# Seven of eight experts leave their rows in memory, and each token fetches its two (decoder trunk with top-2-of-8 experts, one core)

## The chip, the core and the metric

The kernel runs on one core of a Trainium2 chip. The metric is the device time of one execution in microseconds. Before the change it is 1618.49 us, the median of three runs (1618.39 to 1618.80).

## What is computed

A two-layer decoder trunk on 256 tokens of 1024 channels, in float32. The first layer (a state-space mixer and a dense SwiGLU) and the attention of the second lie ahead of everything discussed here. The change is in the last sub-layer, the experts:

```python
def moe_swiglu(h, w_router, b_router, w1, w3, w2):
    ...
    logits = jnp.dot(t, w_router).astype(jnp.float32) + b_router.astype(jnp.float32)
    top_v, top_e = lax.top_k(logits, MOE_TOPK)
    top_w = jax.nn.softmax(top_v, axis=-1)
    ...
    def expert_block(args):
        xb, e = args
        return jnp.dot(jax.nn.silu(jnp.dot(xb, w1[e])) * jnp.dot(xb, w3[e]), w2[e])

    yb = lax.map(expert_block, (xin, blk_e)).reshape(total, D)
    out = jnp.zeros((N + 1, D), t.dtype).at[row_tok].add(
        (yb.astype(jnp.float32) * row_w[:, None]).astype(t.dtype))
```

Each of the 256 tokens goes to two of eight experts. An expert has w1 and w3 of 1024 x 3584 and w2 of 3584 x 1024. What the two experts give is weighted and summed per token; a norm and the residual follow.

## The kernel before

Each engine has a program of its own, written out by hand, and semaphores tie them together: SyncE (SP) issues the loads of weights, ScalarE (ACT), VectorE (DVE), TensorE (PE) and GpSimd (POOL).

**Weights.** An expert's weights come in 42 pieces of 1 MB (`ORDER`, line 88): per unit of 512 hidden channels two of w1, two of w3 and two of w2 (of the unit before). SP loads them (line 457) into a ring of 7 buffers, `raw`; a buffer is free when DVE has split its piece. float32 is multiplied as three products of rounded halves: ACT writes the high half of a piece (`make_high`, line 584), DVE the low one (`make_low`, line 1066), and PE does twelve matmuls of 512 columns with each piece and block (lines 1420 to 1422). There are three buffers of halves (`SPLIT`), so ACT may begin on piece n when PE is done with piece n-3 (the semaphore `used`).

**One expert.** Rows are taken in blocks of 128. An expert with at most 128 tokens has one block, another two; each engine reads the expert's count and branches (`by_blocks`, line 297). `begin` does the first unit's gate matmuls (w1), `rest` its up matmuls (w3) and then, in a loop over the units, gate, up and down (w2). The products of w2 add up in PSUM banks 4 to 7 over the whole expert, and have to leave them before the next expert's down matmuls begin there: PE writes zeros to these banks ahead of the loop (line 1846).

**Gathering.** `row_indices` (lines 1804 and 1324) finds the tokens of an expert: PE multiplies one-hot rows (`onehot`) with token numbers (eight instructions, line 1809), DVE turns the sums into indices (line 1328), and POOL fetches the rows by indirect DMA (line 530) out of `token_rows`, one expert ahead. PE transposes them at the end of the expert before (`gather_half`, line 1799).

**Combining.** When an expert is done, ACT copies its rows from PSUM as `y_high` (line 883), DVE writes the remainder `y_low` (line 1359). PE transposes the expert's 0/1 matrix of places (`turn_placed`, line 1880), which ACT copies out as `placedT` (line 887). `combine` (line 1884) then multiplies it with both halves of the rows, so that each row lands at its token (line 1895), and DVE's `add_up` (line 1372) adds the four quarters, weighted, to `acc`. The next expert's up matmuls wait for the row index (line 1840), and PE's zeros for `add_up` (line 1843).

**Order on PE between two experts i and i+1.** At the end of `rest(i)`: transposes of the last hidden unit, `gather_half(i + 1, 0, ...)`, `turn_placed(i)`, and the last two pieces of w2. Then `begin(i + 1)`, the gate matmuls of two pieces; then `combine(i)`, which holds `row_indices(i + 2)` ahead of its matmuls; then `rest(i + 1)`, the up matmuls of two pieces, the zeros and the loop. On ACT the copies of `y_high` and `placedT` stand behind the high half of the third piece of expert i+1 and ahead of that of the fourth; on DVE `y_low`, `row_indices` and `add_up` stand about the same places of the low halves.

Of the kernel before, what the change touches and what calls it, by code (L numbers as in the profile page):

```python
# [7 lines left out]
F32 = mybir.dt.float32  # L8
# [7 lines left out]
P = 128  # L16
# [121 lines left out]
def trunk(nc, a, out):  # L138

    ctx = ExitStack()  # L140
    with ctx:
# [24 lines left out]
        row_index = sb("row_index", [P, BLOCKS], U32)  # L166
        mask = sb("mask", [P, P])
# [117 lines left out]
        token_rows = nc.dram_tensor("token_rows", (S, D), F32, kind="Internal").ap()  # L285
        xg_full = view(attn, 2048, NT, D)
# [179 lines left out]
        def _(pool):  # L466
# [42 lines left out]
            def gain(buf, name, row, after, count=NT):  # L509
# [10 lines left out]
                           allow_small_or_imprecise_dtypes=True).then_inc(sem("token_ids"), 1)  # L520
# [5 lines left out]
            pool.wait_ge(sem("rows_out"), 16)  # L526
            for e in range(1, E):
                pool.wait_ge(sem("index_ready"), e)
                for b in range(BLOCKS):
                    nc.gpsimd.indirect_dma_start(  # L530
                        out=rows_of[:, b, :], out_offset=None, in_=token_rows,
                        in_offset=bass.IndirectOffsetOnAxis(ap=row_index[:, b:b + 1], axis=0))\
                        .then_inc(sem("rows_in"), 16)
# [3 lines left out]
        def _(act):  # L537
# [335 lines left out]
            def rest(i, blocks, last=False):  # L873
# [6 lines left out]
                used(MOE0 + PER_EXPERT - 1, i)  # L880
                for half in range(2):
# [4 lines left out]
                act.wait_ge(sem("placed_T"), i + 1)  # L886
# [12 lines left out]
            act.wait_ge(sem("routed"), 1)  # L899
            by_blocks(act, 0, begin)  # L900
# [5 lines left out]
            for t in range(NT):  # L906
                act.wait_ge(sem("added"), E * 4 + 2 * (t + 1))
# [5 lines left out]
        def _(dve):  # L913
# [318 lines left out]
            dve.sem_inc(sem("added"), 4)  # L1232
# [103 lines left out]
            def begin(i, blocks):  # L1336
# [6 lines left out]
                if i >= 1:  # L1343
                    walk.upto(MOE0 + FIRST_UP + 1)
                    row_indices(i + 1)
                    add_up(i - 1)
                swiglu(i * STEPS + FFN_STEPS, i, walk, ORDER, MOE0, UNITS, blocks, range(1))

            def rest(i, blocks, last=False):
                walk = expert_pieces(make_low, i, FIRST_UP + SPLIT)  # L1350
                swiglu(i * STEPS + FFN_STEPS, i, walk, ORDER, MOE0, UNITS, blocks, range(1, UNITS + 1))
                if not last:
                    low_of_block(0, i + 1)
                    walk.upto(MOE0 + PER_EXPERT + SPLIT)
                for half in range(2):
                    dve.wait_ge(sem("y_high"), 2 * i + half + 1)
# [6 lines left out]
            def add_up(i, order=(0, 2, 1, 3), at=0):  # L1363

                for k, q in enumerate(order, at):
                    dve.wait_ge(sem("combined"), i * 4 + k + 1)
                    dst = acc[:, q // 2, (q % 2) * BK:(q % 2 + 1) * BK]
                    weight = wgt[:, q // 2, i:i + 1]
                    if i == 0:
                        TS(dst, ps[:, 4 + q, :], weight, None, ALU.mult).then_inc(sem("added"), 1)  # L1370
# [560 lines left out]
```

## Time and profile before

| | |
|---|---|
| median of three runs | 1618.49 us |
| profiled execution | 1619.28 us, span 1617.2 us, mean granted clock 0.993 |
| PE busy | 1533.8 us, 95% of the span |
| DVE busy | 1220.1 us, 75% |
| ACT busy | 998.0 us, 62% |
| POOL busy | 26.0 us, 2% |
| moved by DMA | 432.80 MB, mean 268 GB/s |

Times in rows are microseconds from the start of the span, unless marked ns. Busy time is that of instructions on an engine; PEld is PE's loading of the stationary operand, which overlaps its matmuls. Matmuls are pipelined and their ends are modelled, so the distance from one start to the next tells more than a duration. L1895 is line 1895 of the kernel before. In square brackets stands how long the engine was idle ahead of an instruction, and what ended that.

### The profile page before, as it was taken

To read this page: it belongs to the slowest core of one execution; us is meant where nothing else is said; L and a number is where in the kernel's file an instruction comes from. 1 tells how busy PE (TensorE), PEld (TensorE's weight loads), DVE (VectorE), ACT (ScalarE), POOL (GpSimd) and SP (SyncE) were. 2 spreads that over 40 slices of the span, in tenths; PEclk is the share of its full clock that TensorE was granted. 3 is DMA by queue.
4 is the path that set the end of the run, shared out by engine and by line. 5 is a ranking of instruction groups with operands and counts; after the bars stand their busy time and mean duration, and the time that the engine had idled before them with its cause. 6 is when DMAs were issued, how large, how long until landed. Compare 5 with 4: busy or idle time off the path is not lost.

```text
span 1617.2 us, 21028 instructions
## 1 busy us (share of the span) xinstructions
PE 1533.8 (95%) x7968; PEld 1269.4 (78%) x7969; DVE 1220.1 (75%) x1070; ACT 998.0 (62%) x890; POOL 26.0 (2%) x68
## 2 busy tenths in 40 slices
PE   1779899999999999999999999999999999999997
PEld 1658788878888888888888888888888888888885
DVE  8984555557655444457889889889888889888886
ACT  7444545456653444445776777777777776777774
POOL 1000000000000000000000000000000000000000
PEclk9989999999999999999999999999999999999999
DMA  5158455654444555557999999999999999999992
GB/s 128 34 170 304 152 182 180 204 182 154 148 142 157 182 182 185 194 193 246 379 369 347 380 371 347 363 389 349 370 374 350 366 377 362 362 380 331 364 375 81
DMA packets 191767, 432.80 MB, mean 268 GB/s; under 512 B 14256, under 2 KB 19504, under 8 KB 191536
## 3 DMA queue, kind: packets, MB, share of 16 engines
q1 hardware_dynamic: 188688, 420.94, 74.2%
q0 software_dynamic: 3008, 11.01, 1.8%
q8 instruction: 32, 0.52, 0.1%
q14 instruction: 39, 0.32, 0.1%
HBM read 426.16 MB, written 2.10 MB: 265 GB/s over the span
## 4 chain that ended last, share of the span: by engine, by line
PE 88%; DVE 6%; ACT 4%; issue 1%; DMA 1%; SPq 1%; ACTq 0%; DVEq 0%
PE ps L1420 27%; PE ps L1422 27%; PE ps L1421 27%; PE ps L1452 2%; ACT high L584 1%; PE ps L1895 1%; DVE low L1066 1%; DVE s_prod L1024 1%; ACT high L587 1%; SPq L400 1%; DMA raw<-in_s_w_glu 1%; DVE s_ca L1030 1%; DVE s_wint L1029 0%; DVE s_ca L1028 0%; DVE low L1070 0%
## 5 line engine op out<-in xcount | busy, mean ns | idle before, releaser
L1066 DVE TENSOR_TENSOR low<-raw,high 128x2048 fp32r<-128x2048 f32 x359 | 820.4, 2291 | 217.3 <-ACT high L584 215.6
L584 ACT ACTIVATE high<-raw 128x2048 fp32r<-128x2048 f32 x359 | 688.2, 1917 | 295.9 <-PE ps L1422 277.6
L1420 PE MATMUL ps<-high,xT_hi 128*128 128x512 f32 x1376 | 544.6, 396 | 10.2 <-issue 3.1
L1422 PE MATMUL ps<-high,xT_lo 128*128 128x512 f32 x1376 | 537.7, 391 | 0.0
L1421 PE MATMUL ps<-low,xT_hi 128*128 128x512 f32 x1376 | 536.9, 390 | 0.0
L1420 PEld LDWEIGHTS ps<-high,xT_hi 128*128 128x128 f32 x1376 | 259.2, 188 | 66.6 <-issue 8.2
L1422 PEld LDWEIGHTS ps<-high,xT_lo 128*128 128x128 f32 x1376 | 258.9, 188 | 54.9
L1421 PEld LDWEIGHTS ps<-low,xT_hi 128*128 128x128 f32 x1376 | 259.5, 189 | 51.8
L1420 PE MATMUL ps<-high,hidT_hi 128*128 128x512 f32 x592 | 231.3, 391 | 5.5 <-DVE hidT_lo L1091 5.5
L1422 PE MATMUL ps<-high,hidT_lo 128*128 128x512 f32 x592 | 230.4, 389 | 0.0
L1421 PE MATMUL ps<-low,hidT_hi 128*128 128x512 f32 x592 | 230.4, 389 | 0.0
L1420 PEld LDWEIGHTS ps<-high,hidT_hi 128*128 128x128 f32 x592 | 111.1, 188 | 30.4 <-DVE low L1066 5.0
L1422 PEld LDWEIGHTS ps<-high,hidT_lo 128*128 128x128 f32 x592 | 111.1, 188 | 23.2
L1421 PEld LDWEIGHTS ps<-low,hidT_hi 128*128 128x128 f32 x592 | 111.1, 188 | 22.8
L1070 DVE SCALAR_TENSOR_TENSOR low<-raw,gcol,high 128x512 fp32r<-128x512 f32 x104 | 71.1, 747 | 65.7 <-ACT high L587 65.5
L626 ACT ACTIVATE hidT_hi<-ps 128x512 fp32r<-128x512 f32 (+1 forms) x75 | 43.1, 592 | 117.6 <-PE ps L1452 117.6
L587 ACT ACTIVATE high<-raw,gcol 128x512 fp32r<-128x512 f32 x104 | 66.4, 714 | 32.4 <-PE ps L1422 32.4
L1091 DVE TENSOR_TENSOR hidT_lo<-ps,hidT_hi 128x512 fp32r<-128x512 f32 (+1 forms) x75 | 49.8, 678 | 28.5 <-ACT hidT_hi L626 28.5
L636 ACT ACTIVATE late<-ps 128x512 f32<-128x512 f32 x63 | 37.0, 599 | 36.2 <-PE ps L1422 21.7
L1107 DVE TENSOR_TENSOR late<-late,ps 128x512 f32<-128x512 f32 x63 | 42.4, 682 | 8.0 <-PE ps L1422 8.0
L1452 PE MATMUL ps<-ident,late 128*128 128x128 f32 x296 | 42.3, 272 | 0.0
L1452 PEld LDWEIGHTS ps<-ident,late 128*128 128x128 f32 x296 | 36.1, 141 | 7.8
(305 smaller groups left out, 808.5 us busy)
## 6 DMA issues: line engine op xcount, KB each, us to landing
raw<-in_moe_w SPq DMA_DIRECT2D x336, 1024.0 KB, 6.4
raw<-in_ffn_w SPq DMA_DIRECT2D x31, 1024.0 KB, 5.1
raw<-in_s_w_glu SPq DMA_DIRECT2D x8, 1024.0 KB, 10.7
raw<-in_w_kv SPq DMA_DIRECT2D x8, 1024.0 KB, 5.0
raw<-in_w_q SPq DMA_DIRECT2D x4, 1024.0 KB, 5.1
raw<-in_w_o SPq DMA_DIRECT2D x4, 1024.0 KB, 5.0
s_bc<-in_bc SPq DMA_DIRECT2D x1, 2048.0 KB, 11.4
raw<-in_ffn_w SPq DMA_DIRECT2D x4, 512.0 KB, 4.6
```

The costliest lines, as they stand in the source:

```text
L584: last = nc.scalar.activation(high[:, n % SPLIT, :], raw[:, n % RING, :], ACT.Copy)
L587: last = nc.scalar.activation(piece(high[:, n % SPLIT, :], n)[:, f, :], piece(raw[:, n % RING, :], n)[:, f, :], ACT.Copy, scale=factors[:, ...
L626: nc.scalar.activation(hidT_hi[:, b, 0:m, :], ps[:, 2 + b, 0:m * P] .rearrange("p (m s) -> p m s", m=m), ACT.Copy)\
L636: nc.scalar.activation(gate_sb[b][:, 0:w], ps[:, b, 0:w], ACT.Silu, scale=rstd[:, b:b + 1] if scaled else 1.0)\
L1066: last = TT(low[:, n % SPLIT, :], raw[:, n % RING, :], high[:, n % SPLIT, :].bitcast(F32), ALU.subtract)
L1070: last = STT(out=piece(low[:, n % SPLIT, :], n)[:, f, :], in0=piece(raw[:, n % RING, :], n)[:, f, :], scalar=factors[:, f:f + 1], in1=piec ...
L1091: TT(hidT_lo[:, b, 0:m, :], ps[:, 2 + b, 0:m * P].rearrange("p (m s) -> p m s", m=m), hidT_hi[:, b, 0:m, :].bitcast(F32), ALU.subtract).th ...
L1107: ins = TT(hid[b][:, 0:w], gate_sb[b][:, 0:w], up3, ALU.mult)
L1420: mm(out, left[0], right[0], start=first, stop=False)
L1421: mm(out, left[0], right[1], start=False, stop=False)
L1422: return mm(out, left[1], right[0], start=False, stop=last)
L1452: last = nc.tensor.transpose(ps[:, 2 + b, f * P:(f + 1) * P], hid[b][:, f * P:(f + 1) * P], ident[:])
```

## The change

The rows of experts 0 to 6 are no longer combined on PE. ACT copies them in one piece per block from PSUM to `y_full` and stores them from its own DMA queue to a tensor in memory, `expert_rows`, which has 256 rows for each of the seven experts. POOL first fills the second 128 rows of each with some finite data (seven stores). DVE works out, in expert 0, at which row of `expert_rows` each token's two results will stand, and with which weight (`picks`); a choice that falls on expert 7 gets the weight 0. When expert 6 is stored, POOL fetches each token's two rows by four indirect DMAs, and DVE weights and adds them in the middle of expert 7 (`add_picked`). Only expert 7 is still combined on PE. `turn_placed` and the matrix of places are for expert 7 alone; `row_indices` moves to the end of `rest`, on PE ahead of the last two pieces of w2 where the expert has one block, behind them where it has two. PE's zeros wait for ACT's copy and no longer for `add_up`.

```diff
@@ -283,6 +286,8 @@
         xg = [xg_hi, xg_lo]
         rows_of = xg_lo[:].bitcast(F32)
         token_rows = nc.dram_tensor("token_rows", (S, D), F32, kind="Internal").ap()
+        expert_rows = nc.dram_tensor("expert_rows", ((E - 1) * BLOCKS * P, D), F32, kind="Internal").ap()
+        y_full, second_rows = acc, xg_hi[:].bitcast(F32)
         xg_full = view(attn, 2048, NT, D)
         y_rows = [y_high, y_low]
 
...
@@ -517,19 +522,32 @@
             gain(gain_a, "gain_4_in", a["norms"][1, 3:4, :], "added_2")
 
             nc.gpsimd.iota(token_id[:], [[P, NT]], base=1, channel_multiplier=1,
-                           allow_small_or_imprecise_dtypes=True).then_inc(sem("token_ids"), 1)
+                           allow_small_or_imprecise_dtypes=True).then_inc(sem("masks_ready"), 1)
 
 
             pool.wait_ge(sem("xg_full"), NT)
             pool.wait_ge(sem("routed"), 1)
             nc.gpsimd.dma_start(token_rows.rearrange("(t p) d -> p t d", p=P), xg_full).then_inc(sem("rows_out"), 16)
-            pool.wait_ge(sem("rows_out"), 16)
+            for e in range(E - 1):
+                nc.gpsimd.dma_start(expert_rows[(BLOCKS * e + 1) * P:BLOCKS * (e + 1) * P, :], xg_full[:, 1, :])\
+                    .then_inc(sem("rows_out"), 16)
+            pool.wait_ge(sem("rows_out"), 16 * E)
             for e in range(1, E):
                 pool.wait_ge(sem("index_ready"), e)
+                if e >= 2:
+                    pool.wait_ge(sem("gathered_1"), e - 1)
                 for b in range(BLOCKS):
                     nc.gpsimd.indirect_dma_start(
                         out=rows_of[:, b, :], out_offset=None, in_=token_rows,
                         in_offset=bass.IndirectOffsetOnAxis(ap=row_index[:, b:b + 1], axis=0))\
+                        .then_inc(sem("rows_in"), 16)
+            pool.wait_ge(sem("picks_ready"), 1)
+            pool.wait_ge(sem("y_stored"), 16 * (E - 1))
+            for c, dst in enumerate((acc, second_rows)):
+                for t in range(NT):
+                    nc.gpsimd.indirect_dma_start(
+                        out=dst[:, t, :], out_offset=None, in_=expert_rows,
+                        in_offset=bass.IndirectOffsetOnAxis(ap=pick_index[:, c * NT + t:c * NT + t + 1], axis=0))\
                         .then_inc(sem("rows_in"), 16)
 
 
...
@@ -878,12 +896,24 @@
                     high_of_first_block(i + 1)
                     walk.upto(MOE0 + PER_EXPERT + SPLIT)
                 used(MOE0 + PER_EXPERT - 1, i)
+                if i >= 1:
+                    act.wait_ge(sem("y_stored"), 16 * i)
+                if not last:
+                    for b in range(blocks):
+                        done = nc.scalar.activation(y_full[:, b, :], product_rows(4 + 2 * b), ACT.Copy)
+                    done.then_inc(sem("rows_copied"), 1)
+                    act.wait_ge(sem("rows_copied"), i + 2)
+                    act.wait_ge(sem("rows_out"), 16 * E)
+                    rows = expert_rows[i * BLOCKS * P:(i * BLOCKS + blocks) * P, :]
+                    nc.scalar.dma_start(rows.rearrange("(b p) d -> p b d", p=P), y_full[:, 0:blocks, :])\
+                        .then_inc(sem("y_stored"), 16)
+                    return
                 for half in range(2):
                     for b in range(blocks):
                         done = nc.scalar.activation(y_rows[0][:, b, half * BK:(half + 1) * BK],
                                                     ps[:, 4 + 2 * b + half, :], ACT.Copy)
                     done.then_inc(sem("y_high"), 1)
-                act.wait_ge(sem("placed_T"), i + 1)
+                act.wait_ge(sem("placed_T"), 1)
                 nc.scalar.activation(placedT[:], ps[:, 3, :].rearrange("p (t s) -> p t s", t=BLOCKS), ACT.Copy)\
                     .then_inc(sem("placedT_ready"), 1)
 
...
@@ -1342,35 +1372,59 @@
                 walk = expert_pieces(make_low, i, SPLIT)
                 if i >= 1:
                     walk.upto(MOE0 + FIRST_UP + 1)
-                    row_indices(i + 1)
-                    add_up(i - 1)
                 swiglu(i * STEPS + FFN_STEPS, i, walk, ORDER, MOE0, UNITS, blocks, range(1))
 
             def rest(i, blocks, last=False):
                 walk = expert_pieces(make_low, i, FIRST_UP + SPLIT)
-                swiglu(i * STEPS + FFN_STEPS, i, walk, ORDER, MOE0, UNITS, blocks, range(1, UNITS + 1))
+                base, half_way = i * STEPS + FFN_STEPS, UNITS // 2 + 1
+                swiglu(base, i, walk, ORDER, MOE0, UNITS, blocks, range(1, half_way))
+                if last:
+                    add_picked()
+                swiglu(base, i, walk, ORDER, MOE0, UNITS, blocks, range(half_way, UNITS + 1))
                 if not last:
                     low_of_block(0, i + 1)
                     walk.upto(MOE0 + PER_EXPERT + SPLIT)
+                    row_indices(i + 2)
+                    return
                 for half in range(2):
-                    dve.wait_ge(sem("y_high"), 2 * i + half + 1)
+                    dve.wait_ge(sem("y_high"), half + 1)
                     for b in range(blocks):
                         cols = slice(half * BK, (half + 1) * BK)
                         done = TT(y_rows[1][:, b, cols], ps[:, 4 + 2 * b + half, :], y_rows[0][:, b, cols].bitcast(F32),
                                   ALU.subtract)
                     done.then_inc(sem("y_rows"), 1)
 
-            def add_up(i, order=(0, 2, 1, 3), at=0):
-
+            def picks():
+
+                chain(STT(out=lg, in0=iota_e, scalar=float(BLOCKS * P), in1=slot[:, :, 0:E],
+                          op0=ALU.mult, op1=ALU.add))
+                for c, oh in enumerate((oh1, oh2)):
+                    chain(TT(cand, oh, lg, ALU.mult))
+                    chain(nc.vector.tensor_reduce(pick_at[:, c, :], cand[:, :, 0:E - 1], axis=AX_X, op=ALU.add))
+                    chain(TT(cand, oh, wgt[:, :, 0:E], ALU.mult))
+                    chain(nc.vector.tensor_reduce(pick_weight[:, c, :], cand[:, :, 0:E - 1], axis=AX_X, op=ALU.add))
+                nc.vector.tensor_copy(pick_index[:], pick_at[:].rearrange("p c t -> p (c t)"))\
+                    .then_inc(sem("picks_ready"), 1)
+
+            def add_picked():
+
+                dve.wait_ge(sem("rows_in"), 16 * (BLOCKS * (E - 1) + 2 * NT))
+                for t in range(NT):
+                    TS(acc[:, t, :], acc[:, t, :], pick_weight[:, 0, t:t + 1], None, ALU.mult)\
+                        .then_inc(sem("picks_added"), 1)
+                for t in range(NT):
+                    dve.wait_ge(sem("picks_added"), t + 1)
+                    STT(out=acc[:, t, :], in0=second_rows[:, t, :], scalar=pick_weight[:, 1, t:t + 1],
+                        in1=acc[:, t, :], op0=ALU.mult, op1=ALU.add).then_inc(sem("picks_added"), 1)
+
+            def add_up(i, order, at=0):
+
+                dve.wait_ge(sem("picks_added"), 2 * NT)
                 for k, q in enumerate(order, at):
-                    dve.wait_ge(sem("combined"), i * 4 + k + 1)
+                    dve.wait_ge(sem("combined"), k + 1)
                     dst = acc[:, q // 2, (q % 2) * BK:(q % 2 + 1) * BK]
-                    weight = wgt[:, q // 2, i:i + 1]
-                    if i == 0:
-                        TS(dst, ps[:, 4 + q, :], weight, None, ALU.mult).then_inc(sem("added"), 1)
-                    else:
-                        STT(out=dst, in0=ps[:, 4 + q, :], scalar=weight, in1=dst, op0=ALU.mult, op1=ALU.add)\
-                            .then_inc(sem("added"), 1)
+                    STT(out=dst, in0=ps[:, 4 + q, :], scalar=wgt[:, q // 2, i:i + 1], in1=dst,
+                        op0=ALU.mult, op1=ALU.add).then_inc(sem("added"), 1)
 
             one_hots(0)
             nc.vector.tensor_copy(count[:, 0:E], ps[:, 7, 0:E]).then_inc(sem("routed"), 1)
...
@@ -1387,26 +1441,26 @@
                 TT(xTe[1][at], by_block(ps, half), xTe[0][at].bitcast(F32), ALU.subtract)\
                     .then_inc(sem("first_xT"), 1)
             pieces.upto(MOE0 + SPLIT)
-            placed_one_hots(0)
             dve.wait_ge(sem("routed"), 1)
             one_hots(1)
             row_indices(1)
             by_blocks(dve, 0, begin)
             one_hots(2)
+            placed_one_hots(E - 1)
+            picks()
             for i in range(E - 1):
                 by_blocks(dve, i, rest)
                 by_blocks(dve, i + 1, begin)
-                placed_one_hots(i + 1)
                 if i + 3 <= E:
                     one_hots(i + 3)
             by_blocks(dve, E - 1, lambda i, blocks: rest(i, blocks, last=True))
             dve.wait_ge(sem("gain_4_in"), 16)
             add_up(E - 1, (0, 1))
-            dve.wait_ge(sem("added"), E * 4 + 2)
+            dve.wait_ge(sem("added"), 2)
             times_gain(0, mix_rows[0], gain_a)
             add_up(E - 1, (2, 3), 2)
             add_to_x(0, 3 * NT, "x_final")
-            dve.wait_ge(sem("added"), E * 4 + 4)
+            dve.wait_ge(sem("added"), 4)
             times_gain(1, mix_rows[1], gain_a)
             add_to_x(1, 3 * NT, "x_final")
 
...
@@ -1818,7 +1872,7 @@
 
                 if blocks == BLOCKS:
                     gather_half(i, 1, 0)
-                    pe.wait_ge(sem("placedT_ready"), i)
+                    pe.wait_ge(sem("index_ready"), i + 1)
                     gather_half(i, 1, 1)
                     pe.wait_ge(sem("xTe_ready_1"), i)
                 else:
...
@@ -1840,7 +1894,7 @@
                 pe.wait_ge(sem("index_ready"), i + 1)
                 for k in range(2):
                     up_half(ups, token_block, MOE0 + 2 + k, k, i)
-                pe.wait_ge(sem("added"), i * 4 + 4)
+                pe.wait_ge(sem("rows_copied"), i + 1)
                 for b in range(blocks):
                     for half in range(2):
                         mm(ps[:, 4 + 2 * b + half, :], zeros[:].broadcast_to([1, P]), zeros[:].broadcast_to([1, BK]),
...
@@ -1864,32 +1918,34 @@
                 else:
                     gather_half(i + 1, 0, 0)
                     gather_half(i + 1, 0, 1)
-                if blocks == 1:
-                    turn_placed(i)
+                if blocks == 1 and last:
+                    turn_placed()
+                elif blocks == 1:
+                    row_indices(i + 2)
                 pe.wait_ge(sem("hidT_ready"), after(base, UNITS - 1, blocks - 1, blocks))
                 for k in range(2):
                     down_half(end - 2 + k, k, blocks, False, k == 1, i)
-                if blocks == BLOCKS:
-                    turn_placed(i)
-
-            def turn_placed(i):
-
-                pe.wait_ge(sem("placed_ready"), NT * i + NT)
+                if blocks == BLOCKS and last:
+                    turn_placed()
+                elif blocks == BLOCKS:
+                    row_indices(i + 2)
+
+            def turn_placed():
+
+                pe.wait_ge(sem("placed_ready"), NT)
                 for b in range(BLOCKS):
                     for t in range(NT):
                         turned = nc.tensor.transpose(ps[:, 3, b * S + t * P:b * S + (t + 1) * P],
                                                      placed[:, t, b * P:(b + 1) * P], ident[:])
                 turned.then_inc(sem("placed_T"), 1)
 
-            def combine(i, blocks, order=(0, 2, 1, 3), fill=0, last_one=False):
-
-                keep_busy(0, fill)
-                pe.wait_ge(sem("placedT_ready"), i + 1)
-                if not last_one:
-                    row_indices(i + 2)
-                for q in order:
+            def combine(i, blocks):
+
+                keep_busy(0, 4)
+                pe.wait_ge(sem("placedT_ready"), 1)
+                for q in range(4):
                     t, half = q // 2, q % 2
-                    pe.wait_ge(sem("y_rows"), 2 * i + half + 1)
+                    pe.wait_ge(sem("y_rows"), half + 1)
                     for b in range(blocks):
                         for part in range(2):
                             last = mm(ps[:, 4 + q, :], placedT[:, b, t * P:(t + 1) * P],
...
@@ -1900,14 +1956,13 @@
             pe.wait_ge(sem("zeros_set"), 1)
             pe.wait_ge(sem("routed"), 1)
             by_blocks(pe, 0, begin_first)
-            pe.wait_ge(sem("token_ids"), 1)
+            pe.wait_ge(sem("masks_ready"), 4)
             row_indices(1)
             with pe.Fori(0, E - 1) as i:
                 by_blocks(pe, i, rest)
                 by_blocks(pe, i + 1, begin)
-                by_blocks(pe, i, combine)
             by_blocks(pe, E - 1, lambda i, blocks: rest(i, blocks, last=True))
-            by_blocks(pe, E - 1, lambda i, blocks: combine(i, blocks, range(4), 4, True))
+            by_blocks(pe, E - 1, combine)
 
 
 # ---- launch: one core; arrays laid out, in the types that they come in ----
```

## Rows read from the trace of the kernel before

**Rows 1.** Page, busy time, share of the span and instructions of each engine
```profile
PE 1533.8 (95%) x7968; PEld 1269.4 (78%) x7969; DVE 1220.1 (75%) x1070; ACT 998.0 (62%) x890; POOL 26.0 (2%) x68
```

**Rows 2.** Windows: PE, PEld, DVE, ACT, POOL busy; granted clock, DMA share, GB/s
```profile
871.00:995.00 124.00, 123.39 (x566) 101.71 (x565) 110.34 (x70) 90.30 (x61) 2.28 (x3) 1.00 1.01 366
900.00:920.00 20.00, 20.00 (x92) 16.57 (x91) 17.42 (x10) 15.02 (x12) 0.00 (x0) 1.00 1.01 378
```

**Rows 3.** Waits from 860 to 1590 us: us in total, times, longest us
```profile
ACT high L584 <- PE ps L1422: 125.8, 160, 2.8
...
PEld ps L1420 <- DVE low L1066: 5.1, 10, 0.8
```

**Rows 4.** Waits of SP's queue from 860 to 1590 us
```profile
SPq L457 <- DVE low L1066: 578.4, 245, 4.4
```

**Rows 5.** Line 1328: ns min/median/max, first and last start us
```profile
L1328 DVE TENSOR_SCALAR row_index<-ps x8: 150/154/160, 508.6 to 1487.7; 128x2 uint32<-128x2 f32 x8
```

**Rows 6.** Timeline, hand-over from expert 1 to 2: start us, us, engine, line
```profile
865.04 1.07 ACT L883 ACTIVATE y_high<-ps 128x512 fp32r<-128x512 f32 x2
...
866.47 1.93 ACT L584 ACTIVATE high<-raw 128x2048 fp32r<-128x2048 f32 x1
...
868.40 0.94 PE L1809 MATMUL ps<-token_id,onehot 128*128 128x1 f32 x8
868.57 2.28 DVE L1066 TENSOR_TENSOR low<-raw,high 128x2048 fp32r<-128x2048 f32 x1
868.65 0.60 ACT L636 ACTIVATE late<-ps 128x512 f32<-128x512 f32 x1 [0.26 <-PE ps L1422]
...
869.49 1.92 ACT L584 ACTIVATE high<-raw 128x2048 fp32r<-128x2048 f32 x1 [0.24 <-issue]
...
870.77 0.15 DVE L1328 TENSOR_SCALAR row_index<-ps 128x2 uint32<-128x2 f32 x1
...
871.15 0.39 PE L1420 MATMUL ps<-high,xT_hi 128*128 128x512 f32 x1
```

**Rows 7.** Timeline, last unit of expert 1
```profile
856.17 0.60 PE L1880 MATMUL ps<-ident,placed 128*128 128x128 f32 x4
856.37 1.02 ACT L859 ACTIVATE xT_hi<-ps 128x1024 fp32r<-128x1024 f32 x1 [0.23 <-PE ps L1799]
856.55 0.68 DVE L1091 TENSOR_TENSOR hidT_lo<-ps,hidT_hi 128x512 fp32r<-128x512 f32 x1
...
857.37 0.49 PE L1420 MATMUL ps<-high,hidT_hi 128*128 128x512 f32 x1 [0.60 <-DVE hidT_lo L1091]
```

**Rows 8.** Timeline, hand-over from expert 0 to 1
```profile
743.21 0.95 PE L1809 MATMUL ps<-token_id,onehot 128*128 128x1 f32 x8
...
747.79 0.39 PE L1420 MATMUL ps<-high,xT_hi 128*128 128x512 f32 x1
```

**Rows 9.** Lines 457 and 530: issues of weights, their landing, and indirect fetches
```profile
L457 SPq DMA_DIRECT2D raw<-in_moe_w x336: 372/373/397, 411.4 to 1577.8; - x168
...
DMA to landing us min/median/max: 4.7/6.4/9.1
...
L530 POOL DMA_INDIRECT xg_lo<-token_rows,row_index x14: 935/939/1950, 509.9 to 1366.0; - x14
```

**Rows 10.** DVE's groups by line and form: busy us, mean ns of one
```profile
L1250 DVE TENSOR_SCALAR mix<-mix,attn 128x256 f32<-128x256 f32 x8 | 2.8, 348 | 0.0
...
L1286 DVE SCALAR_TENSOR_TENSOR attn<-x,rstd,gain_b 128x1024 f32<-128x1024 f32 x2 | 2.5, 1280 | 0.0
...
L1249 DVE TENSOR_SCALAR mix<-mix,attn 128x128 f32<-128x128 f32 x8 | 2.3, 286 | 0.3
```

**Rows 11.** Timeline in the middle of expert 7
```profile
1541.73 2.29 DVE L1066 TENSOR_TENSOR low<-raw,high 128x2048 fp32r<-128x2048 f32 x1
...
1544.19 0.39 PE L1420 MATMUL ps<-high,hidT_hi 128*128 128x512 f32 x1
...
1544.87 0.39 PE L1420 MATMUL ps<-high,xT_hi 128*128 128x512 f32 x1
```

More of the change, by code:

```diff
@@ L166, in trunk @@
         row_index = sb("row_index", [P, BLOCKS], U32)
+        pick_at = sb("pick_at", [P, 2, NT])
+        pick_weight = sb("pick_weight", [P, 2, NT])
+        pick_index = sb("pick_index", [P, 2 * NT], U32)
         mask = sb("mask", [P, P])
@@ L899, in _ @@
             act.wait_ge(sem("routed"), 1)
+            act.sem_inc(sem("rows_copied"), 1)
             by_blocks(act, 0, begin)
@@ L906, in _ @@
             for t in range(NT):
-                act.wait_ge(sem("added"), E * 4 + 2 * (t + 1))
+                act.wait_ge(sem("added"), 2 * (t + 1))
                 square_of(mix_rows[t], t, junk_late)
@@ L1231, in _ @@
             chain(nc.vector.memset(count[:, E:E + 1], 0))
-            dve.sem_inc(sem("added"), 4)
             pieces.upto(Q0 + SPLIT)
```

## The prediction, made before the changed kernel was run

> **What bounds the kernel now.** I read the page's busy list, then the windows by stage, the waits, the hand-overs between experts on the timeline, and last the DMA rows.
>
> TensorE (PE) is busy 95% of the span [rows 1], and in the stage of one expert 123.39 of 124 us at the full granted clock (1.00, 2.4 GHz) [rows 2]. A busy PE is not yet the bound, so the waits decide: from 860 to 1590 us ScalarE (ACT) waits 125.8 us for PE to give weight buffers back, while PE's weight loads wait only 5.1 us for VectorE (DVE) [rows 3]. The queue that loads the weights waits 578.4 us for buffers to come free [rows 4]: its ring is full, so transfers are early. PE issues without a gap and the others follow. What is taken from PE's program shortens the time, unless the next one in line cannot follow.
>
> Expert 0 has two blocks of rows, experts 1 to 7 have one (the combine runs 16 matmuls after expert 0 and 8 after each other). An expert of one block takes (1487.7 - 870.77) / 5 = 123.4 us, from one index conversion to the next [rows 5, 6].
>
> **What it removes on PE.** At each hand-over PE ends the next expert's gate matmuls, runs eight index sums, then the combine, and starts the up matmuls only when DVE has written the row index. From 1 to 2 the sums start at 868.40 and the ups at 871.15 [rows 6]: 2.75 us. With the change the combine is gone, the index sums stand ahead of the last two down pieces, and the index was written one expert earlier. There, PE now runs four transposes of `placed` at 856.17 and then waits 0.60 us until 857.37 for DVE's `hidT_lo`, which runs from 856.55 for 0.68 us, to 857.23 [rows 7]. The transposes go and the sums (0.94 us by their row [rows 6]) take their place: 856.17 + 0.94 = 857.11, still before 857.23. So the removed transposes give nothing and the moved sums cost nothing; cover is that wait, and without it they would cost 0.4 us. Gain: 2.75 us at each of the six hand-overs of a one-block expert, 16.5 us. From 0 to 1 the sums start at 743.21 and the ups at 747.79 [rows 8]: 4.58 us. There the sums move to the end of the down pieces, where no wait covers them: 0.94 us, less 0.60 for the transposes that leave [rows 7], so about 0.4. Gain 4.58 - 0.4 = 4.2 us. Together 20.7 us.
>
> **What is late next: ACT.** The up matmuls' second piece needs the fourth split of the expert. Before, ACT copies `y_high` from 865.04, then `placedT`, and starts that split at 866.47; it ends at 868.40, DVE's half starts at 868.57 and takes 2.28 us [rows 6], so the piece is ready at 870.85. With the change PE wants it at 868.40 + 2.73 (twelve matmuls at a pitch of (1544.87 - 1544.19) / 3 = 0.227 us [rows 11]) = 871.13: 0.28 us of room. ACT's program changes there. It copies 1024 columns (1.02 us, the like copy [rows 7]), waits for its own copy to end, issues the store, and only then meets the branch on the token count. No ACT-issued transfer is in the trace. SyncE's issue takes 0.37 us, and GpSimd's indirect one 0.94 us [rows 9]. ACT's sequencer now runs ahead through the branch while the copies work; behind a wait it cannot. The nearest row for that is the next branch: Silu starts at 868.65, the next split at 869.49, 0.84 us later, though Silu itself lasts 0.60. So: 865.04 + 1.02 + 0.1 (the wait, an estimate) + 0.37 + 0.84 = 867.37 in place of 866.47, 0.90 late, less 0.28 of room: PE stalls about 0.65 us per hand-over. Bounds: 0, where issue and branch hide, and 1.5 us, with 0.94 for the issue and a little more at the branch. I take 0.65, as the SyncE row is the nearest in kind; seven times, 4.5 us. Behind the waiting ACT stand that split and the next Silu; DVE and then PE wait for them. The wait for the store of the expert before, 120 us old, costs nothing (landing takes 9.1 us at most [rows 9]).
>
> **What it adds on DVE.** At the hand-over DVE loses `y_low`, the index wait and four accumulations; it was not late there, so that gives nothing. In the last expert, half way, it gets two multiplications and two multiply-adds of 1024 columns in one go. A multiplication of 256 columns takes 348 ns, of 128 columns 286: 0.348 + 768 x 0.00048 = 0.72 us for 1024. A multiply-add of 1024 takes 1.28 [rows 10]. Sum 2 x 0.72 + 2 x 1.28 = 4.0, pitch somewhat shorter: 3.9 us. They stand ahead of the low half of the next gate piece, which runs from 1541.73 to 1544.02 and which PE wants at 1544.87 [rows 11]. Room 0.85, less some 0.15 us of signalling: PE stalls 3.9 - 0.7 = 3.2 us, once; later pieces regain their lead, since ACT and PE wait as well. Bounds: 1.8 us if the four overlap better, 4.5 if their waits are exposed.
>
> **Elsewhere.** GpSimd issues seven further stores (0.5 MB each) early in expert 0, and the index of the first gather waits for them; expert 1 needs those rows some 230 us later. The ten small operations for the picks lie in expert 0, where a piece lasts PE twice as long. The four indirect fetches wait on GpSimd behind the last gather and the last store, some 45 us ahead of DVE's use. All at nothing; the cover is that distance, and a fetch that came late would stop DVE, then PE, by what it is late.
>
> **Sum.** -20.7 + 4.5 + 3.2 = -13.0 us. The profiled execution lasted 1619.28 us (span 1617.2), 0.8 above the median of 1618.49; from the median the forecast is 1605.5 us.
>
> **Rivals.**
> 1. ACT's store hides: issue and branch cost under 0.3 us. For it: nothing on ACT but those 0.9 us is new, and both parts are taken from other places. Then -20.7 + 3.2 = -17.5, 1601 us.
> 2. The waits cost more: ACT's stall at its bound (7 x 1.5 = 10.5 us) and DVE's at 4.5: -5.7, 1613 us. Against it: it needs the far row twice.
> 3. Slower: the transfers become the bound. Now one expert moves 366 GB/s over 124 us, with the DMA engines busy in every slice (share 1.01) [rows 2]. With the store (0.52 MB), the weights (44.04) and the gather (1.05), an expert moves 45.6 MB, and at a PE pace of 121.3 us that asks for 376 GB/s. If 366 were the ceiling, an expert would take 124.6 us, 1.2 more than now: six times 1.2 plus 3.2 for DVE gives 1629 us. It decides from the point where landing (6.4 us median [rows 9]) grows past what the ring covers: seven pieces of 2.8 us, less some 4.3 us of splitting, 15 us. Against it: 20 us inside an expert move 378 GB/s [rows 2], where PE asks for no more, and the ring is full. The Trainium skill, DMA: Bandwidth & Descriptors, Specifications, gives a core's share of the memory as about 358 GB/s; by that figure an expert of 45.6 MB would take 127.4 us and the time would come to about 1646 us (an estimate from that page). The trace does not agree: 366 GB/s over a whole expert is already above it.
> 4. The change does not do what it says: PE's time at the hand-over passes to another wait, as the ups wait for the fourth split whatever PE does. For it: room of only 0.28 us. To eat all 20.7 us the split would have to come 3 us late each time; no row is that long. Then 1618 to 1621 us.
>
> **How the numbers follow.** Forecast 0.47, rival 1 0.26, rival 2 0.14, rival 3 0.07, rival 4 0.06. The range reaches from rival 1 with DVE's lower bound (-20.7 + 1.8 = -18.9, 1599.5) to rival 2 (1613) and holds the first three cases, 0.87, less what falls beyond their edges. A change of 0.2%, 3.2 us, is about what a measurement of this kernel tells from none. Faster: the first three, 0.87. Within 0.2%: 0.06, rival 4. Slower: 0.07, rival 3.
>
> **What would show it.** Right: expert to expert 121.3 us in place of 123.4; gate matmuls followed at once by up matmuls; in those a PE wait of about 0.65 us for the second up piece's low half, whose cause is ACT's split starting about 1.3 us after the copy ends; one PE stall of about 3 us in the middle of the last expert; the granted clock at 1.00 in between; landing of the weights below 10 us. Wrong: an ACT wait of over 2 us at the store, landing that climbs through each expert, or a DVE that stands at the fetched rows. The prediction is wrong if the hand-over still shows 2 us between gate and up matmuls.

## The result and the profile after

The kernel after the change takes 1614.14 us, the median of 13 runs (1610.59 to 1616.39); the kernel before takes 1618.87 beside it (13 runs, 1618.15 to 1620.72). The ratio is 0.9968 with a 95% interval of 0.9960 to 0.9976: 0.3% faster. The forecast was 1605.5, with a range that ended at 1613.0: the direction came, but less than half of the gain. The profiled execution of after lasted 1612.32 us (span 1610.5), 6.7 of span less than that of before.

The page of after first: busy time, share of the span and instructions of each engine, against [rows 1].

```profile
PE 1520.5 (94%) x7876; PEld 1256.0 (78%) x7877; DVE 1194.9 (74%) x1026; ACT 992.6 (62%) x875; POOL 39.4 (2%) x79
```

PE lost 13.3 us of work and the span 6.7: about half of the work that went has turned into idle PE. To see where, one takes a marker that every expert has, here PE's zeros ahead of the loop over the units. The timeline of PE in after (start us, us, engine, line):

```profile
740.24 0.95 PE L1863 MATMUL ps<-token_id,onehot 128*128 128x1 f32 x8
...
752.70 0.70 PE L1900 MATMUL ps<-zeros 1*128 1x512 f32 x2
...
874.45 0.70 PE L1900 MATMUL ps<-zeros 1*128 1x512 f32 x2
...
1483.78 0.70 PE L1900 MATMUL ps<-zeros 1*128 1x512 f32 x2
```

740.24 is where the last down matmuls of expert 0 are through; the other three are the zeros of experts 1, 2 and 7. In before the down matmuls are through at 737.30, and the zeros stand at 753.32, 876.71 and 1493.70. So the span divides into four stretches:

| stretch | before | after | change | forecast |
|---|---|---|---|---|
| start to the end of expert 0 | 737.30 | 740.24 | +2.94 | 0 |
| that end to the zeros of expert 1 | 16.02 | 12.46 | -3.56 | -4.2 + 0.65 = -3.55 |
| six experts, zeros to zeros | 740.38 | 731.08 | -9.30 | 6 x (-2.75 + 0.65) = -12.6 |
| zeros of expert 7 to the end | 123.5 | 126.7 | +3.2 | +3.2 |

Two stretches come out as forecast. 2.94 us are lost in a stretch to which the forecast gave nothing, and 3.3 in the six hand-overs.

**The hand-over from 1 to 2**, timeline of after, against [rows 6, 7]:

```profile
855.74 0.95 PE L1863 MATMUL ps<-token_id,onehot 128*128 128x1 f32 x8
856.12 0.68 DVE L1122 TENSOR_TENSOR hidT_lo<-ps,hidT_hi 128x512 fp32r<-128x512 f32 x1
856.94 0.49 PE L1474 MATMUL ps<-high,hidT_hi 128*128 128x512 f32 x1 [0.25 <-DVE hidT_lo L1122]
...
864.59 1.01 ACT L903 ACTIVATE mix<-ps 128x1024 f32<-128x1024 f32 x1
865.63 0.34 ACTq L908 DMA_DIRECT2D expert_rows<-mix  x1
867.20 1.92 ACT L602 ACTIVATE high<-raw 128x2048 fp32r<-128x2048 f32 x1 [1.60 <-issue]
...
870.44 0.39 PE L1476 MATMUL ps<-high,xT_lo 128*128 128x512 f32 x1
871.50 0.50 PE L1474 MATMUL ps<-high,xT_hi 128*128 128x512 f32 x1 [0.67 <-DVE low L1097]
871.84 0.39 PE L1475 MATMUL ps<-low,xT_hi 128*128 128x512 f32 x1
```

The index sums lie in the wait for `hidT_lo`, as worked out (0.25 of it is left), and gate matmuls are followed by up matmuls without the 2.75 us of [rows 6]. ACT stands 1.60 us between copy and fourth split, and PE waits 0.67 for the second up piece. The 1.60 us are 0.29 more than the 1.31 that the prediction's terms make. PE's wait understates its loss: matmuls otherwise start 0.227 apart, here 1.06 lie between 870.44 and 871.50 and 0.34 to the next, so 0.95 us are gone (0.65 were forecast). The idle time is counted from a modelled end, and the first matmul after it is slow. Over the seven hand-overs PE's waits are 0.25, 0.67, 0.84, 0.74, 0.61, 0.81 and 1.21, and ACT's idle times 1.2 to 2.1.

**The entry into PE's loop over experts**, ahead of expert 0's up matmuls. The timeline of PE and DVE in after:

```profile
508.10 0.95 PE L1863 MATMUL ps<-token_id,onehot 128*128 128x1 f32 x8
...
509.09 0.16 DVE L1358 TENSOR_SCALAR row_index<-ps 128x2 uint32<-128x2 f32 x1 [7.52 <-PE ps L1863]
...
511.43 0.49 PE L1474 MATMUL ps<-high,xT_hi 128*128 128x512 f32 x1 [2.38 <-issue]
...
512.67 0.51 PE L1476 MATMUL ps<-high,xT_lo 128*128 128x512 f32 x1
...
515.54 0.63 PE L1474 MATMUL ps<-high,xT_hi 128*128 128x512 f32 x1
...
516.32 0.40 PE L1476 MATMUL ps<-high,xT_lo 128*128 128x512 f32 x1
```

The same place in before (it was not among the rows of before):

```profile
507.60 0.95 PE L1809 MATMUL ps<-token_id,onehot 128*128 128x1 f32 x8
510.03 0.49 PE L1420 MATMUL ps<-high,xT_hi 128*128 128x512 f32 x1 [1.48 <-issue]
```

Windows of after (columns as in [rows 2]: the last three are granted clock, DMA share, GB/s):

```profile
500.00:505.00 5.00, 5.00 (x24) 4.14 (x23) 1.57 (x3) 2.06 (x2) 0.00 (x0) 1.00 1.04 410
505.00:510.00 5.00, 4.05 (x23) 3.42 (x21) 0.16 (x1) 2.84 (x4) 0.00 (x0) 1.00 0.78 271
...
512.00:514.00 2.00, 2.00 (x8) 1.59 (x7) 2.00 (x2) 0.00 (x0) 1.73 (x1) 0.70 0.60 227
514.00:516.00 2.00, 2.00 (x7) 1.54 (x6) 1.09 (x1) 0.00 (x0) 0.00 (x0) 0.50 0.85 251
```

and of before:

```profile
500.00:505.00 5.00, 5.00 (x24) 4.14 (x23) 1.57 (x5) 2.56 (x2) 0.00 (x0) 1.00 0.64 210
505.00:510.00 5.00, 3.55 (x21) 3.00 (x19) 0.16 (x1) 2.84 (x4) 0.07 (x1) 1.00 0.02 7
```

The fill runs until about 506 us, and a piece of weights that in before had landed by then comes behind it: 271 GB/s where there had been 7. PE stands 2.38 us instead of 1.48. The last semaphore it waits for there is the row index, which DVE has written by 509.25 us, 2.2 us before PE goes on; the view puts the rest down to "issue". Then its granted clock falls from 1.00 to 0.50, the lower of its levels (1.2 GHz): nine starts from 512.67 to 516.32 take 3.65 us instead of 9 x 0.227 = 2.04. So 0.5 (already late at 508) + 0.9 + 1.6 = 3.0: the 2.94 of the table. The 0.5 is not shown to come from the fill: over all profiles the sums start between 506.8 and 508.2, at 507.9 in one without a fill (e8, below) and at 507.0 in one with the early fill (e3).

**The middle of expert 7**, timeline of after, against [rows 11]:

```profile
1531.86 1.41 DVE L1413 TENSOR_SCALAR mix<-mix,pick_weight 128x1024 f32<-128x1024 f32 x2
1533.18 2.48 DVE L1417 SCALAR_TENSOR_TENSOR mix<-xg_hi,pick_weight,mix 128x1024 f32<-128x1024 f32 x2
1535.57 6.69 DVE L1097 TENSOR_TENSOR low<-raw,high 128x2048 fp32r<-128x2048 f32 x3
...
1537.91 0.50 PE L1474 MATMUL ps<-high,xT_hi 128*128 128x512 f32 x1 [2.75 <-DVE low L1097]
```

From 1531.86 to 1533.18 + 2.48 = 1535.66 DVE is away for 3.8 us, against 3.9 worked out, and PE waits once. After's waits from 860 to 1590 us (total, times, longest) answer to [rows 3]:

```profile
ACT high L602 <- PE ps L1476: 113.9, 156, 1.4
...
ACT high L602 <- issue: 10.8, 7, 2.1
PEld ps L1474 <- DVE low L1097: 10.6, 7, 3.2
PE ps L1474 <- DVE low L1097: 7.6, 7, 2.8
```

ACT still waits for PE 156 times: PE sets the pace, apart from seven places. Of the 10.8 us in which ACT stands at "issue", 10.5 are six stores; PE's 7.6 us for `low` are six hand-overs and the 2.75 of expert 7.

**The transfers**, windows of after inside experts 2 and 7, against [rows 2]:

```profile
871.00:995.00 124.00, 122.40 (x557) 100.72 (x558) 107.72 (x62) 91.24 (x60) 1.87 (x2) 1.00 0.99 376
880.00:900.00 20.00, 20.00 (x91) 16.53 (x90) 16.97 (x10) 15.31 (x11) 0.00 (x0) 1.00 1.04 409
...
1500.00:1520.00 20.00, 20.00 (x92) 16.54 (x90) 17.62 (x10) 14.87 (x10) 0.00 (x0) 1.00 1.04 413
```

376 GB/s over an expert, what the new pace asks for, and 413 at best: 366 was a demand and not a ceiling. The Trainium skill, HBM Reference, Specifications (TRN2), has a core that streams alone well above its share, at about 425 GB/s; the trace agrees with 413, and not with the share of 358 as a bound.

### The profile page after: what moved, and what is told of

Read it like the earlier page. It is cut to its first block, busy times and chain, and to the rows that moved or that the text cites. A ratio compares the mean times of both kernels' runs of the same rounds, so it can differ in the third digit from the quotient of the medians.

```text
span 1610.5 us, 20763 instructions
## 1 busy us (share of the span) xinstructions
PE 1520.5 (94%) x7876; PEld 1256.0 (78%) x7877; DVE 1194.9 (74%) x1026; ACT 992.6 (62%) x875; POOL 39.4 (2%) x79
## 4 chain that ended last, share of the span: by engine, by line
PE 83%; DVE 8%; ACT 5%; issue 2%; DMA 1%; SPq 1%; ACTq 0%; DVEq 0%
PE ps L1474 26%; PE ps L1476 26%; PE ps L1475 26%; DVE low L1097 2%; ACT high L602 2%; PE ps L1506 2%; DVE s_prod L1055 1%; ACT high L605 1%; SPq L405 1%; DMA raw<-in_s_w_glu 1%; DVE s_ca L1061 1%; ACT mix L903 0%; DVE s_wint L1060 0%; DVE s_ca L1059 0%; DVE low L1101 0%
## 5 line engine op out<-in xcount | busy, mean ns | idle before, releaser
L654 ACT ACTIVATE late<-ps 128x512 f32<-128x512 f32 x63 | 36.9, 597 | 35.5 <-PE ps L1476 20.2
```

The costliest lines, as they stand in the source:

```text
L654: nc.scalar.activation(gate_sb[b][:, 0:w], ps[:, b, 0:w], ACT.Silu, scale=rstd[:, b:b + 1] if scaled else 1.0)\
```

## The experiments

The theory from the two traces: PE's gain of 20.7 us is there, and three places give back most of it: ACT's wait and store ahead of its branch, DVE's additions in the middle of expert 7, and the seven fill stores beside the loop entry. PE's long waits at the last two are moreover followed by a lower clock in some executions. Against it stand explanations without a place: transfers that slow each stage, or a scatter of the chip. Before took 1618.64 us beside the first four kernels (12 runs), 1619.17 beside the others (9 runs); time is the median of the kernel's runs. The two groups ran on different chips, so a difference between a kernel of the first and one of the second is uncertain by at least those 0.5 us.

| kernel | what differs from after | us | ratio to before, 95% interval |
|---|---|---|---|
| e1_again | nothing | 1613.32 | 0.9978 (0.9967 to 0.9989) |
| e2_late_fill | fill behind the first gather | 1610.41 | 0.9940 (0.9927 to 0.9954) |
| e3_store_behind_silu | ACT's wait and store one step later | 1605.29 | 0.9913 (0.9899 to 0.9926) |
| e4_add_at_end | additions at the end of expert 7 | 1609.90 | 0.9943 (0.9929 to 0.9956) |
| e5_wait_kept | as e3, the wait alone stays | 1608.35 | 0.9926 (0.9913 to 0.9940) |
| e6_store_and_add | e3 and e4 | 1601.63 | 0.9891 (0.9877 to 0.9905) |
| e7_all_three | e2, e3 and e4 | 1598.88 | 0.9876 (0.9861 to 0.9891) |
| e8_no_fill | e3 and e4, no fill at all | 1599.00 | 0.9872 (0.9857 to 0.9887) |

**e1_again.** The kernel after once more, unaltered.

> The changed kernel once more, unaltered, for a second profile. The 13 runs of it lie between 1610.6 and 1616.4 us, those of before between 1618.2 and 1620.7; the first profile lasted 1612.3. Theory (PE's two long waits, 2.4 us at the entry of its loop over the experts and 2.75 us in the middle of expert 7, let the granted clock fall in some executions and not in others): the second profile differs from the first around 510 to 520 us or around 1535 to 1545 us, by 1 to 3 us in each place, with a granted clock below 1 there, and the hand-overs agree within 0.2 us each. Rival (transfers vary): the landing of weights or the hand-overs differ, at full clock.

Windows of e1_again (granted clock third from the end):

```profile
512.00:514.00 2.00, 2.00 (x10) 1.65 (x9) 2.00 (x2) 0.00 (x0) 1.59 (x1) 1.00 0.62 213
514.00:516.00 2.00, 2.00 (x10) 1.68 (x9) 0.95 (x1) 0.00 (x0) 0.00 (x0) 1.00 0.87 245
...
1535.00:1538.00 3.00, 1.20 (x4) 0.97 (x5) 3.00 (x2) 1.06 (x1) 0.00 (x0) 0.86 0.31 115
1538.00:1541.00 3.00, 3.00 (x9) 2.38 (x8) 3.00 (x2) 0.00 (x0) 0.00 (x0) 0.57 0.91 302
```

The wait at the loop entry is about as long as in after (2.26 us against 2.38), but here the clock stays up, and falls behind the 2.75 us in expert 7 instead: zeros to end take 128.2 us, not 126.7. The waits belong to the program, the fall of the clock to the execution. Two falls or none would make some 3 us of the scatter from 1612.67 to 1618.34; that they do is not shown, as the mean granted clocks of the seven runs do not follow their times (0.991 at 1617.18 us, 0.989 at 1612.81). The hand-overs did not repeat within 0.2 us: one expert took 122.7 us, another 122.3, where ACT stood 2.6 and 2.2 us ahead of the fourth split. That part missed.

**e2_late_fill.** The fill stands behind the first gather, when expert 0's loop is under way.

```diff
-            for e in range(E - 1):
-                nc.gpsimd.dma_start(expert_rows[...], xg_full[:, 1, :])...
-            pool.wait_ge(sem("rows_out"), 16 * E)
+            pool.wait_ge(sem("rows_out"), 16)
...
+                if e == 1:
+                    for f in range(E - 1):
+                        nc.gpsimd.dma_start(expert_rows[...], xg_full[:, 1, :])...
```

> The seven stores that fill expert_rows stand behind the first gather instead of ahead of it. Theory (the fill's transfers delay PE where it enters its loop, at about 510 us, and the longer wait then lets the clock fall): PE's wait there goes from 2.4 us back to about 1.5 us, granted clock 1.00 from 510 to 520 us, expert 0 about 2.5 us shorter, total 1611 to 1612 us. Rival (the wait and the clock come from the changed program of PE or DVE at that place, not from the transfers): the wait stays at 2.4 us and the total at 1614 us.

1610.41 us, 2.9 below e1_again. The wait at the loop entry is 1.26 us, and the clock is 1.00 from 508 to 518 (in expert 7 it falls, as in e1_again). The bytes are the same and lie beside the same engines; only their place has changed. A general price of the transfers would have stayed, and so would one of the changed programs of PE and DVE.

**e3_store_behind_silu.** ACT goes straight from its copy to the next split, and does the wait and the store behind the next Silu. It now always stores both blocks, so no count is asked for.

```diff
                     done.then_inc(sem("rows_copied"), 1)
-                    act.wait_ge(sem("rows_copied"), i + 2)
-                    act.wait_ge(sem("rows_out"), 16 * E)
-                    ...
                     return
...
                        range(1))
+                if i >= 1:
+                    act.wait_ge(sem("rows_copied"), i + 1)
+                    act.wait_ge(sem("rows_out"), 16 * E)
+                    rows = expert_rows[(i - 1) * BLOCKS * P:i * BLOCKS * P, :]
+                    nc.scalar.dma_start(rows..., y_full[:, 0:BLOCKS, :])...
```

> ACT waits for its copy and issues the store only behind the next expert's Silu; it stores both blocks of 128 rows always (another 0.5 MB for each one-block expert). Theory (the wait and the issue ahead of the branch hold back the fourth split and so PE): the split follows the copy without a gap, PE's wait of 0.7 to 0.9 us in the up matmuls goes, a hand-over takes 1.0 us less, expert to expert 120.8 instead of 121.8 us, total 6 to 7 us less, 1607 to 1608 us. Rival (the transfers of the store hold PE back): more is stored, so the period stays at 121.8 us or grows, total 1614 us or more.

Timeline of ACT in e3, the same hand-over:

```profile
862.86 1.01 ACT L909 ACTIVATE mix<-ps 128x1024 f32<-128x1024 f32 x1
863.76 1.91 ACT L602 ACTIVATE high<-raw 128x2048 fp32r<-128x2048 f32 x1
866.48 0.60 ACT L654 ACTIVATE late<-ps 128x512 f32<-128x512 f32 x1 [0.80 <-PE ps L1477]
866.56 0.37 ACTq L894 DMA_DIRECT2D expert_rows<-mix  x1
867.79 3.72 ACT L602 ACTIVATE high<-raw 128x2048 fp32r<-128x2048 f32 x2 [0.71 <-issue]
```

No idle time between copy and split, no wait of PE in the up matmuls, and 0.71 us of idle behind the issue and the branch that follows it, where ACT has room. An expert takes (1475.62 - 750.98) / 6 = 120.77 us, zeros to zeros, against 121.85 in after; PE's part alone asks for 123.4 - 2.75 = 120.65. The time falls by 8.0 against e1_again, more than the 6 to 7 expected.

**e4_add_at_end.** DVE's additions stand behind its last split of expert 7.

```diff
-                if last:
-                    add_picked()
                 swiglu(base, i, walk, ORDER, MOE0, UNITS, blocks, range(half_way, UNITS + 1))
+                if last:
+                    add_picked()
```

> DVE adds the fetched rows behind its last split of expert 7, where it was idle for 6.5 us in the kernel before, and no longer in the middle of that expert. Theory (the four operations hold back one split, and PE with it): PE's wait of 2.75 us goes, expert 7 is 3.2 us shorter, total about 1611 us, and less scatter between runs. Rival (expert 7 is longer because of the 2 MB of fetched rows beside its weights): expert 7 stays 3 us longer than before the change, total 1614 us.

Timeline of DVE in e4:

```profile
1589.51 1.41 DVE L1413 TENSOR_SCALAR mix<-mix,pick_weight 128x1024 f32<-128x1024 f32 x2
1590.83 2.47 DVE L1417 SCALAR_TENSOR_TENSOR mix<-xg_hi,pick_weight,mix 128x1024 f32<-128x1024 f32 x2
1596.05 1.29 DVE L1393 TENSOR_TENSOR y_low<-ps,y_high 128x512 fp32r<-128x512 f32 x2 [2.75 <-ACT y_high L913]
```

The same 3.8 us (1589.51 to 1593.30), now followed by 2.75 us in which DVE waits anyway: no split stands behind them. Zeros to end 123.6 us (1485.51 to 1609.1), as before the change, and 3.4 less in the median than e1_again.

**e5_wait_kept.** As e3, but ACT's wait for its own copy stays ahead of the branch: it parts the wait from the issue. Against e3:

```diff
                     done.then_inc(sem("rows_copied"), 1)
+                    act.wait_ge(sem("rows_copied"), i + 2)
                     return
```

> As with the store behind Silu, but ACT keeps its wait for the end of its own copy ahead of the branch. Theory (the wait keeps ACT's program from running ahead through the branch, so wait and branch cost together, and the issue of 0.34 us only adds to them): the fourth split starts some 1.2 us after the copy instead of 1.6, PE still waits 0.3 us in the up matmuls, expert to expert 121.2 us, total 1607 to 1609 us. Rival (the issue is the whole cost): the split follows the copy without a gap, period 120.8 us, total 1605.3 us as without the wait.

Timeline of e5, ACT and PE:

```profile
864.23 1.01 ACT L909 ACTIVATE mix<-ps 128x1024 f32<-128x1024 f32 x1
866.42 1.92 ACT L602 ACTIVATE high<-raw 128x2048 fp32r<-128x2048 f32 x1 [1.18 <-issue]
...
870.72 0.50 PE L1476 MATMUL ps<-high,xT_hi 128*128 128x512 f32 x1 [0.25 <-DVE low L1099]
```

Without any transfer to issue ACT still stands 1.18 us: a wait for its own copy, and behind it the branch that it otherwise passes while the copy works. It does so at each hand-over from 1 to 2 on (1.17 to 1.19), and an expert takes (1480.01 - 752.41) / 6 = 121.27 us, zeros to zeros, where 121.2 were expected. By the medians 3.1 us of e3's gain are given back, but e5's five runs scatter over 4.9 us. The profiles say the same: from the end of expert 0 to the zeros of expert 7, e5 takes 3.3 us more than e6 below, and after, e1, e2 and e4 take 7.1 to 9.0 more. So 3.8 to 5.6 us belong to the issue ahead of the branch. It was expected to add its own 0.34 us to each idle time; in after it adds 0.4 to 1.0, so that held at some hand-overs only.

**e6_store_and_add.** e3 and e4 together.

> The store behind Silu and the addition at the end of expert 7, the fill where the change put it. Theory (separate losses that add up): period 120.8 us, no PE wait of 2.75 us, total 1605.3 - 4 = 1601 us. Rival (one hides the other): above 1603 us.

1601.63: 8.3 below e4 and 3.7 below e3, where e3 and e4 had come out 8.0 and 3.4 below e1_again. The two losses add up, as those of two separate places must.

**e7_all_three and e8_no_fill.** All three losses away; and, as ACT stores both blocks anyway, the fill left out altogether.

> The store behind Silu, the addition at the end, and the fill behind the first gather. Theory: what the fill costs at PE's loop entry, 2.5 to 3 us with the clock's fall, comes on top: 1598 to 1599 us, runs within 1.5 us of each other, granted clock 1.00 from 500 to 1590 us. Rival (the scatter and the rest come from the transfers): 1601 us, scatter of 3 us as before.

> As the last, without the fill: ACT always stores both blocks, so every row that can be fetched has been written. Theory: the fill behind the first gather was hidden, so within 0.5 us of the kernel with all three, 1598 to 1599 us. Rival (the fill's 3.7 MB cost time wherever they stand): 1 to 2 us less.

1598.88 and 1599.00, 20.3 and 20.2 us below before. A late fill is hidden: leaving it out gives nothing more. The runs lie within 0.9 us in three of e7's four and within 1.5 in e8, where after's lay within 5.8; the fourth of e7, 1600.97, misses the 1.5 us that were expected. The waits of e7 from 860 to 1590 us:

```profile
ACT high L603 <- PE ps L1478: 107.2, 155, 1.3
...
ACT high L603 <- issue: 4.3, 6, 0.7
...
PEld ps L1476 <- DVE low L1099: 2.0, 6, 0.3
...
PE ps L1476 <- DVE hidT_lo L1124: 1.3, 5, 0.3
```

PE's matmuls no longer wait for `low` at all, its weight loads 0.3 us at a hand-over; ACT's idle at the store, 0.7 each, lies under its waits for PE.

## Why the prediction missed, step by step

- **What bounds the kernel**: right. PE's order of issue sets the time, and what left its program came back as time wherever the next in line could follow.
- **What it removes on PE**, -20.7 us: right. With the three losses away the kernel is 20.2 us faster than before (e8), and by the zeros of e6 the hand-overs gave 4.1 + 15.9 = 20.0. The sums lay in the wait for `hidT_lo`, as the rows of that wait said.
- **What is late next: ACT**: the mechanism right, its size not, and this is the largest part of the miss. The wait, the issue and the branch in sum kept ACT idle for 1.2 to 2.1 us in after (up to 2.6 in e1 and e4) where 1.31 was worked out. 4.5 us were forecast, 8.3 measured (e4 to e6; 7.1 to 9.0 by the zeros), inside the bounds of 0 to 10.5. Of the 1.31, wait and branch had 0.94 and took 1.18 (e5): the nearest row for the branch, [rows 6], had no wait ahead of it. The issue had 0.37, from SyncE's row, and added 0.4 to 1.0. An ACT wait of over 2 us at the store, which the prediction named as a sign of being wrong, came at one of after's seven hand-overs (2.14).
- **What it adds on DVE**: right in the profile of after, 3.2 forecast and measured; 3.7 by the medians (e3 to e6). Behind that wait the clock fell in four of the five profiles that have it, and zeros to end then took 1.5 us more, 2.8 in e5; the forecast had the clock at 1.00.
- **Elsewhere, "All at nothing"**: this step failed. It looked at when the stored rows are needed, 230 us later, and not at what PE does while the stores run. They cost 2.8 us (e6 to e7) or 2.9 (e1 to e2): a longer wait at the loop entry, and in five of the six profiles that have it the lower clock behind it. Picks and fetches cost nothing that a wait of PE shows.

The account closes: 1598.9 + 2.8 + 3.7 + 8.3 = 1613.7, against 1613.3 and 1614.1 measured; each term is a difference of two medians and uncertain by 1 us or more. Of the miss of 8.6 us against the forecast, 3.8 are the size of ACT's term, 2.8 the fill, 0.5 DVE with the clock, 0.5 PE's part, and the rest (1.0) scatter between medians.

Of the rivals, 1 (the store hides) and 3 (transfers as the bound) are refuted by ACT's 1.60 us and by 413 GB/s. Rival 4 had the mechanism in part, as the up matmuls did wait for the fourth split, but that took 8.3 of the 20.7 us and not all. Rival 2 gave 1613, almost the time that came, but with DVE at its bound, which did not happen, and without the fill. The range ended there because no term for the fill was in it: with 2.8 us as that term's bound it would have held the result.

Two things stay open. How the transfers lengthen PE's wait at the loop entry was not tried, but the traces' DMA records narrow it. The page lists two queues of the kind "instruction". In all ten profiles one of them, q8, moves a packet of 16 KB at this place. In the four without the early fill it starts 0.4 us ahead of the index sums; in the six with it, where the late piece of weights is under way, 0.5 to 0.7 us behind their start. PE's first up matmul comes 1.65 to 1.87 us after the packet's end in all ten. So PE waiting for its next instructions, held up beside that piece, fits each profile; that PE waits for this packet is argued, not shown. And why ACT's idle at the store varies from 1.5 to 2.6 us between the hand-overs from 1 to 2 on, where e5 without the issue stays at 1.17 to 1.19, is not known.

## What to carry to other kernels

A wait for an engine's own result ahead of a branch can cost more than the wait (1.18 us in e5, none in e3), since the engine can no longer run ahead: put it, and the store behind it, after the next operation whose result has slack. A transfer that nobody awaits soon can still have a price at the moment in which it runs, so look at what the bounding engine does just then, here where it entered its loop. To find where a gain went, take a marker that each pass has (here the zeros) and compare the distances from start to start, since a wait in the profile is less than what it costs.

## What the hardware showed beyond expectation

PE's wait at the loop entry, which no semaphore ends, was 2.25 to 2.46 us in all six profiles with the early fill and 1.26 to 1.86 in the four without it (before, e2, e7, e8). Behind the waits of 2.25 to 2.46 us there, and those of 2.75 in expert 7, the granted clock fell to its lower level in nine of eleven cases, at 1.5 to 1.6 us each and 2.8 in one (e5, expert 7); behind the four entry waits of up to 1.86 us it never did. The same wait in the same program went either way: after and e1_again have the fall in opposite places. The Trainium skill, TensorE: Matmul & The Clock Gate, What's actually happening, calls the point at which the clock rises at a kernel's start run-variable, as the chip's watch on the engine's activity runs free of the program; for the fall, these two executions agree. And an indirect fetch of 128 rows, 0.94 us of GpSimd at best [rows 9], took 2.6 to 3.0 us in three of after's four fetches for expert 7, without harm here. The weights beside it are not shown to be the cause: the gathers for experts 3 to 7 in before ran beside them too and took 0.94.
